# Gate and up matmuls of a SwiGLU layer: both token halves together in each k step

### What is the reference?

```python
h2 = rmsnorm(x, norm2_gain[layer]) * (1.0 + scale2) + shift2
ffn = (jax.nn.silu(h2 @ w_gate[layer]) * (h2 @ w_up[layer])) @ w_down[layer]
x = x + gate2 * ffn
```

### What was edited?

`feature_block` no longer runs the four chains of a block one after another. It runs gate for both halves, then up for both halves. Within each k step six matmuls follow one another, going to and fro between the banks of the two halves: high weights by high data of both halves, high weights by low data of both, low weights by high data of both. The waits on the preceding block are now for both halves at once. The first block keeps the old order under a name of its own. The other engines' code is unchanged.

```diff
@@ -1278,25 +1278,41 @@
                     transpose_x2(t - 1)
 
 
-            def feature_block(f, b, first=False):
+            def feature_block(f, b):
+
+                for s, chain_done in ((0, gate_chain), (1, up_chain)):
+                    hi, lo = wgu[b][2 * s], wgu[b][2 * s + 1]
+                    pe.wait_ge(gu_lo_done, 2 * f + s + 1)
+
+                    pe.wait_ge((silu_done, actf_done)[s], 2 * (f - 1) + 2)
+                    for k in range(KT):
+                        for n in range(2):
+                            pe.matmul(bank(2 * n + s), hi[:, k, :], h_hi[:, k, n * HALF:(n + 1) * HALF],
+                                      start=k == 0, stop=False)
+                        for n in range(2):
+                            pe.matmul(bank(2 * n + s), hi[:, k, :], h_lo[:, k, n * HALF:(n + 1) * HALF],
+                                      start=False, stop=False)
+                        for n in range(2):
+                            last = pe.matmul(bank(2 * n + s), lo[:, k, :], h_hi[:, k, n * HALF:(n + 1) * HALF],
+                                             start=False, stop=k == KT - 1)
+                            if k == KT - 1:
+                                last.then_inc(chain_done, 1)
+
+            def first_block(f, b):
 
                 for n in range(2):
                     tok = slice(n * HALF, (n + 1) * HALF)
                     for s, chain_done in ((0, gate_chain), (1, up_chain)):
                         if n == 0:
                             pe.wait_ge(gu_lo_done, 2 * f + s + 1)
-                        if first:
-
-                            pe.wait_ge(h2_done, NT // 2 if n == 0 else NT)
-                            pe.wait_ge(x1a_done if n == 0 else x1_done, NT)
-                        if not first:
-
-                            pe.wait_ge((silu_done, actf_done)[s], 2 * (f - 1) + n + 1)
+
+                        pe.wait_ge(h2_done, NT // 2 if n == 0 else NT)
+                        pe.wait_ge(x1a_done if n == 0 else x1_done, NT)
                         for k in range(KT):
                             last = mm3(bank(2 * n + s), wgu[b][2 * s][:, k, :], wgu[b][2 * s + 1][:, k, :],
                                        h_hi[:, k, tok], h_lo[:, k, tok], k == 0, k == KT - 1)
                         last.then_inc(chain_done, 1)
-                        if first and n == 0 and s == 0:
+                        if n == 0 and s == 0:
                             transpose_x2(NT - 1)
 
             def down(p, par, first=False):
@@ -1315,7 +1331,7 @@
                                    wd_hi[:, q, col], wd_lo[:, q, col], q == 0, q == 1)
                     last.then_inc(down_chain, 1)
 
-            feature_block(0, 0, first=True)
+            first_block(0, 0)
             feature_block(1, 1)
 
             def pair_step(p, par, first=False):
```

### Where does the old version spend its time?

How to read it: one execution, slowest core, us unless ns; L and a number is a source line. 1 busy time by engine, 2 the same in 40 slices (tenths; PEclk the granted TensorE clock), 3 DMA queues, 4 the chain that set the end, 5 groups by cost and what they waited for, 6 DMA issues and landing times.

```text
span 1128.6 us, 12266 instructions
## 1 busy us (share of the span) xinstructions
PE 1023.1 (91%) x4716; PEld 845.1 (75%) x4716; DVE 465.4 (41%) x741; ACT 276.2 (24%) x511; POOL 375.3 (33%) x234
## 2 busy tenths in 40 slices
PE   2079999984599989999999999999999999999998
PEld 1058888773477768888888888888888888888887
DVE  5658889799545531230413122141312213141224
ACT  1225545445123332211111211111121111112010
POOL 1324564544923325331413132151323215132210
PEclk9579999987699999999999999999999999999999
DMA  8753452224621012202111030212103021211003
GB/s 286 261 179 115 145 168 97 94 93 157 238 91 56 19 35 77 87 26 75 38 56 57 1 100 13 74 37 74 37 0 111 0 74 37 74 37 37 0 0 150
DMA packets 67814, 93.32 MB, mean 83 GB/s; under 512 B 3280, under 2 KB 51136, under 8 KB 67776
## 3 DMA queue, kind: packets, MB, share of 16 engines
q1 hardware_dynamic: 62256, 80.82, 21.4%
q10 hardware_dynamic: 5520, 12.00, 3.1%
HBM read 84.02 MB, written 8.78 MB: 82 GB/s over the span
## 4 chain that ended last, share of the span: by engine, by line
PE 74%; DVE 12%; POOL 5%; DMA 3%; issue 3%; ACT 2%; SPq 0%; ACTq 0%; DVEq 0%; POOLq 0%
PE ps L1097 24%; PE ps L1099 23%; PE ps L1098 23%; DMA stage<-in_w_ada 3%; POOL wo_lo L698 2%; DVE xn L1029 2%; DVE acc L847 2%; DVE xn L902 1%; PE ps L1156 1%; POOL rs_qk L684 1%; DVE nmax L953 1%; DVE s_sb L952 1%; DVE x L1051 1%; DVE den L881 1%; DVE qn L994 1%
## 5 line engine op out<-in xcount | busy, mean ns | idle before, releaser
L1062 DVE TENSOR_TENSOR act_f<-silu_sb,ps 128x512 f32<-128x512 f32 x44 | 30.3, 688 | 393.0 <-PE ps L1099 379.0
L756 POOL TENSOR_TENSOR wg_lo<-raw_g,wg_hi 128x1024 fp32r<-128x1024 f32 x22 | 52.8, 2401 | 343.4 <-ACT wg_hi L567 343.4
L1074 DVE TENSOR_TENSOR x<-x,ps 128x512 f32<-128x512 f32 x176 | 120.9, 687 | 103.5 <-PE ps L1099 103.5
L1099 PE MATMUL ps<-h_hi,wu_lo 128*128 128x512 f32 x352 | 137.9, 392 | 0.0
L1098 PE MATMUL ps<-h_lo,wu_hi 128*128 128x512 f32 x352 | 137.8, 391 | 0.0
L1097 PE MATMUL ps<-h_hi,wu_hi 128*128 128x512 f32 x352 | 137.7, 391 | 0.0
L1097 PE MATMUL ps<-h_hi,wg_hi 128*128 128x512 f32 x352 | 137.2, 390 | 0.0
L1098 PE MATMUL ps<-h_lo,wg_hi 128*128 128x512 f32 x352 | 137.1, 390 | 0.0
L1099 PE MATMUL ps<-h_hi,wg_lo 128*128 128x512 f32 x352 | 137.1, 389 | 0.0
L1099 PE MATMUL ps<-wd_hi,act_lo 128*128 128x512 f32 x352 | 137.1, 389 | 0.0
L1098 PE MATMUL ps<-wd_lo,act_hi 128*128 128x512 f32 x352 | 137.1, 389 | 0.0
(11 more groups left out here) (155 smaller groups left out, 1673.3 us busy)
## 6 DMA issues: line engine op xcount, KB each, us to landing
stage<-in_w_ada SPq DMA_DIRECT2D x48, 512.0 KB, 5.7
raw_g<-in_w_gate SPq DMA_DIRECT2D x22, 512.0 KB, 3.6
raw_u<-in_w_up SPq DMA_DIRECT2D x22, 512.0 KB, 3.8
raw_d<-in_w_down SPq DMA_DIRECT2D x11, 1024.0 KB, 5.9
stage<-in_w_in SPq DMA_DIRECT2D x10, 512.0 KB, 4.2
x_st<-in_x ACTq DMA_DIRECT2D x8, 512.0 KB, 4.8
mixed_scratch<-mT ACTq DMA_DIRECT2D x8, 512.0 KB, 6.8
stage<-in_w_out SPq DMA_DIRECT2D x8, 512.0 KB, 3.7
```

The source lines that it names most:

```text
L756: pool.tensor_tensor(wgu[b][2 * s + 1][:, :, :], (raw_g, raw_u)[s][:, :, :], wgu[b][2 * s][:, :, :].bitcast(F32), ALU.subtract).then_inc(g ...
L1062: dve.tensor_tensor(act_f[:, :], silu_sb[:, :], bank(2 * n + 1), ALU.mult).then_inc(actf_done, 1)
L1074: dve.tensor_tensor(xt, xt, bank(4 + j % 4), ALU.add).then_inc(down_evac, 1)
L1099: return pe.matmul(dst, s_lo, m_hi, start=False, stop=stop)
```

### What were the times without the change?

| | |
|---|---|
| median of 3 runs | 1127.53 us |
| profiled execution, its span | 1128.6 us |
| PE busy | 1023.1 us (91%) |
| PEld (weight loads) busy | 845.1 us (75%) |
| DVE, ACT, POOL busy | 465.4, 276.2, 375.3 us |

### Faster or slower?

New time over old: 1.022, so slower.

| | before | after |
|---|---|---|
| median of the runs | 1128.2 us (4 runs, 1126.92 to 1132.89) | 1153.9 us (4 runs, 1151.48 to 1157.05) |
| ratio, 95% interval | | 1.022 (1.019 to 1.025) |
| profiled span | 1128.6 us | 1150.4 us |
| feed-forward stage in the trace | 728.6 us | 753.2 us |
| PE busy | 1023.1 us (91%) | 1027.8 us (89%) |

A forecast was written before the change was run, and what follows sets the result against it. TensorE's matmuls were taken to bound the feed-forward stage. 1127.5 + 22 (ten waits) + 2.3 (last down stage) - 1 (ScalarE overlaps) = 1151 us, range 1145 to 1156, with a 0.92 chance of slower.

The forecast's parts named there:

- No gain from shared weights or alternating banks: Feed-forward matmuls, 0.22 to 0.23 us apart: neighbours sharing weights, each with its own 0.19 us load, or alternating banks get no faster.
- Where the waits fall: PE idles after blocks 1, 3, ... 19, ten times, 22 us; a down stage hides it after even blocks; block 21's last down stage waits.
- The size of the ten waits: Between adjacent feature blocks, act_f, act_hi, silu and a weight load take 2.64 us instead of 0.45: about 2.2 us idle each.
- ScalarE's overlap: Small overlaps of ScalarE's instructions give back about 1 us of the whole sum.
- a first weight load: At the end of the chain before the next block's gate matmul, a first weight load adds about 0.2 us.
- The last down stage: After block 21 it waits for act_lo of the first half: about 2.3 us.
- The way to the other side: Alternating banks or shared weights close 0.013 us of spacing over 2016 matmuls: 26 us, ending at 1125 us; chance of faster 0.03.

### Why the prediction held, and the term that it missed

The kernel became 2.2% slower (1153.9 us against 1128.2). The feed-forward part goes block by block through the features; a block makes a gate sum and an up sum for each half of the tokens. Two blocks at a time follow each other directly (an odd one, then an even one); behind each even block but the first TensorE runs a down-projection stage of 21.8 us, which needs nothing of that block. The main cause: when a block works on both token halves in step, both up sums end with the block. The second half's silu, for which the next block's gate matmuls wait, can only come after VectorE has used the single silu tile for the first half. TensorE then stands idle ten times for 1.8 us. That is 17.8 us in the profile's count, and 20.5 us from matmul start to matmul start, with the slower starts; an eleventh wait and its aftermath at the last down stage make up 3.9 us. With a silu tile for each half and both silus ahead of the rounding step (`act_hi`), and nothing of TensorE's order put back, the kernel took 1131.81 us against 1128.54 before.

Point by point:

- **No gain from shared weights or alternating banks.** The prediction took this from neighbours that already shared weights and were no closer. It holds. There are 4716 weight loads before and 4716 after, matmuls keep 0.227 us spacing (96 in 21.76 us), and with the new order in the even blocks alone the kernel took 1128.26 us, the same as before. The Trainium skill, TensorE: Matmul & The Clock Gate, section Step-by-step: what each phase is for, says that loading weights is an instruction apart from the matmul so that one load can serve many matmuls. In these traces that saving is not there to be had by order alone: each matmul still brings its own load of 0.19 us, hidden under the matmul before it.
- **Where the waits fall.** Predicted: after each of the ten odd blocks that another block follows, none behind the even ones, one at the last down stage. The waits of the changed kernel are those eleven.
- **The size of the ten waits.** Predicted 2.2 us each less 0.1 for ScalarE's overlap; measured 2.05 us by the period of a pair (67.33 us against 65.28). The overlap is in the trace: silu starts 0.53 us after act_hi, which takes 0.63. The 0.2 us that the prediction gave to a first weight load is made up otherwise: from silu's end (718.14 + 0.58) to the first matmul (718.78) are only 0.06 us, and 0.13 us come from the matmuls behind it, which start farther apart at first. That the sum of these two is near 0.2 is luck.
- **The last down stage: this term was mis-sized.** The prediction gave it "about 2.3 us", all of it waiting. It cost 3.9 us. The wait and the slower start were 2.3 us, as forecast; with a silu tile for each half only they were left, and the stage was 2.3 us longer than before. But in the trace of the changed kernel TensorE ran at full clock for over a microsecond after the wait and then at 1.2 GHz to 1127.9 us, which added 1.6 us (the granted clock of that 4 us stretch was 0.57). No term of the sum stood for the clock. The miss was small against 24 us: the stage grew by 24.6 us where the sum had 23.3, as the ten waits came out 0.5 us under their 21.
- **The time.** The forecast of 1151 us is 2.9 us short of the median of 1153.9. The stage explains 1.3 us of that, and the start from 1127.5 instead of 1128.2 explains 0.7. The rest of 0.9 us lies between one trace and a median of four runs that span 1151.48 to 1157.05, and no run here says where it comes from.
- **The way to the other side,** matmuls closer together and worth 26 us, did not occur anywhere: the interleaved blocks that no wait precedes take 21.76 us for 96 matmuls, as before.

Two other runs bound the cause. With gate of both halves ahead of up of both, but each sum run to its end, the kernel took 1128.51 us: the same tile and the same order on ScalarE, yet no wait, since the first up sum ends at three quarters of the block. With the changed order and only ScalarE's silu moved ahead of act_hi, it took 1151.11 us: the ten waits fell from 17.8 to 13.2 us, but the feed-forward stage by just 1.9 us, as the later act_hi pushed back VectorE's emptying of the down-projection banks (0.2 us in each pair of blocks) and lengthened the last wait (0.5 us).

### What carries over to other kernels?

When sums that ended at different times are made to end together, look at who consumes them: a staging tile shared by the two turns the second consumer into a serial step behind the first, and the next producer pays for it wherever no other work stands between. Interleave only where independent work follows, or give each sum its own staging tile first, and let the engine that fills the tiles do so ahead of its later steps; check on the trace whether neighbours with the same weights already start closer together before expecting anything from sharing. Moving a short instruction ahead on one engine can cost more than half of its gain one stage later (here 2.7 of 4.6 us), so compare the length of the stage and not only the wait that was aimed at.

### What did the runs show of the hardware?

- Waits of equal length did not have equal effects on the clock. The ten waits of 1.8 us each were followed by full clock (the granted clock was 1.00 over 425 to 1119 us of the changed kernel, all ten of them within it). After the last one, 2.05 us, matmuls ran at full clock from 1123.07 and dropped to half speed at 1124.55, until 1127.9, in the changed kernel; with a silu tile for each half, a wait of 2.04 us was followed by full clock throughout. With a last wait of 2.6 us the matmuls were 0.43 us apart almost from the start, until 1124.5 us (the kernel with only ScalarE's silu moved ahead of act_hi). The Trainium skill, TensorE: Matmul & The Clock Gate, section What's actually happening, says that the throttled clock is the default and that activity releases it; a drop to half speed after a wait agrees. Why one wait of 2 us was followed by a drop and another was not stays open.
- The first matmuls after a wait start somewhat farther apart even at full clock: the block after a wait takes 21.89 us instead of 21.76.
- Two successive ScalarE instructions with no dependence between them overlap: silu starts 0.53 us into an act_hi of 0.63 us.
